# First strip pair of the second block's feed-forwards: multiplied before the root, with ScalarE's and VectorE's order behind it rearranged

## What was changed

- TensorE multiplies the first strip pair with x g, without r. The rounded part and the rest of x g are made tile by tile in the seam (ScalarE `fold` and VectorE `fold_add` with a gain; in q0 `x_rest` in `seam`). The statistics stand between the pair's tiles: after the sixth tile, or in q0 one statistic after each tile. The second strip follows the first with a lag of three tiles. The filler matmuls there go.
- VectorE multiplies the pair's two results by r (`first_pair`); ScalarE takes Silu of the first (`first_gate`), VectorE multiplies (`first_up`).
- Third and fourth strip both get buffers of their own (`LH`, `LL`) and are split ahead of the root; they are multiplied tile by tile together (`next_two`) on x g r, which overwrites x g, a tile at a time, when the second strip has used it (`lead_used`).
- The four input sums move from GpSimd to VectorE (`t_sum`), and VectorE's and ScalarE's order behind it is written anew, half-blocks of weights between the last tiles. Pair 2 uses the `acc` banks.
- In q1 and q3 SyncE issues the loads of the first two pair strips (`extra`) earlier, between the loads of the output projection; in q0 GpSimd's first weight sums wait for the seam's sixth tile.

The core of it, VectorE:

```diff
-                third_lo()
+                slot[0] += 4
+                lead_lo(0)
+                lead_lo(1)
                 wait_r()
                 x_norm(0)
-                x_norm(4)
-                for k in range(4):
-                    x_lo(k)
...
-                plain_up(0)
-                split_lo()
+                x_norm(1)
+                for t in range(KT):
+                    x_lo(t)
+                    if t + 2 < KT:
+                        x_norm(t + 2)
+                    if 4 <= t < KT - 1:
+                        lo_block()
+                first_pair()
+                t_sum(0)
+                t_sum(1)
                 lo_block()
+                first_up()
+                t_lo(1)
+                t_lo(0)
+                t_sum(2)
+                f_lo(0)
+                second_up()
                 lo_block()
-                f_lo(0)
-                for a in range(4):
-                    t_lo(a)
-                plain_up(1)
+                t_lo(2)
+                t_sum(3)
                 lo_block()
-                lo_block()
+                t_lo(3)
                 f_lo(1)
                 for j, (a, b, _, _) in enumerate(CHUNKS2):
-                    lo_block()
+                    if j:
+                        lo_block()
                     for n in range(a, b + 1):
                         c11(n)
-                        lo_block()
+                        if n > PLAIN2:
+                            lo_block()
+                def first_pair():
                     dve.wait_ge(strip_done, data.up(2))
+                    link(nc.vector.tensor_tensor(like(GS[:, :], TALL), view(acc[0], TALL), like(rB[:, :], TALL), ALU.mult), evacuated, ev)
+                    link(nc.vector.tensor_tensor(like(US[:, :], TALL), view(acc[1], TALL), like(rB[:, :], TALL), ALU.mult), evacuated, ev)
```

ScalarE, behind the root:

```diff
+                for i in range(KT):
+                    x_hi(i)
+                    if 3 <= i < KT - 1:
+                        hi_block()
                 nc.scalar.preload_act_table(ACT.Silu)
-                plain_gate(0)
-                split_hi()
+                first_gate()
+                t_hi(0)
+                t_hi(1)
+                act.wait_ge(prod_ready, prod.up())
+                ev.up()
+                f_hi(0)
+                p1(PLAIN2)
+                second_gate()
                 hi_block()
                 hi_block()
...
+                t_hi(2)
+                u2(PLAIN2)
                 wait_evacuated(2)
                 f_hi(1)
+                t_hi(3)
                 for j, (a, b, _, _) in enumerate(CHUNKS2):
...
                     for n in range(a, b + 1):
-                        hi_block()
+                        if n > PLAIN2:
+                            hi_block()
                         g1(n)
-                        u2(n)
+                        if n > PLAIN2:
+                            u2(n)
                         hi_block()
```

TensorE:

```diff
+                    strip_ready()
+                    for n in range(KT):
+                        pe.wait_ge(xl_ready, xlr.up())
+                        tile(0, n)
+                        if n == lag:
+                            strip_ready()
+                        if n >= lag:
+                            tile(1, n - lag)
+                        if q == 0 and n:
+                            x_stat(n - 1, TALL)
+                        if q and n == 5:
+                            fold_stats()
+                    if q == 0:
+                        x_stat(KT - 1, TALL)
+                    for n in range(KT - lag, KT):
+                        tile(1, n)
...
-                fold_stats(4, 8)
                 ffn2(2 * i + 1)
```

More of the change, by code:

```diff
@@ L81 @@
 NPAIR2 = FT - PLAIN2
-ORDER8 = (0, 4, 1, 5, 2, 6, 3, 7)
 SLOTS_F = 9
@@ L604, in _ @@
                 strips(first, IN2, w0 - first)
-                strips(first + IN2, MERGE2 + KT, w0 - first)
+                strips(first + IN2, MERGE2 + 2, w0 - first)
+                sp.wait_ge(prod_ready, LAYERS * FT + KT * (i + 1) + 2 * i + 1)
+                for k in range(2):
+                    sp.dma_start(extra[k][:, :], weights[w0 + IN2 + MERGE2 + KT + 4 + k]).then_inc(ring_in[k], 16)
+                strips(first + IN2 + MERGE2 + 2, KT - 2, w0 - first)
                 ffn2_strips(2 * i + 1, first + IN2 + MERGE2 + KT, w0 + IN2 + MERGE2 + KT)
@@ L949, in third_hi @@
                 act.wait_ge(staged[p], stg[p].up(16))
[L950 removed]
+                nc.scalar.copy(LH[k][:, :], stage[p][:, :]).then_inc(hi_ready, 1)
             def ffn2(q, gains=None):
[L953 removed]
+                first, base, nxt = free.now() - 4, NB2 * q, [0]
                 p0 = first % 2
@@ L1298, in layer2 @@
                 logs_and_exps()
-                for c in range(KT - 1):
+                for c in range(KT):
                     split_hi()
                     wait_evacuated()
-                    fold(c)
-                wait_evacuated()
-                fold(KT - 1)
-                split_hi()
-                third_hi()
+                    fold(c, gain2(i, 2, c))
+                lead_hi(0)
+                lead_hi(1)
                 token_scale()
-                ffn2(2 * i + 1)
+                ffn2(2 * i + 1, (lambda m: gain2(i + 1, 0, m)) if i + 1 < LAYERS else None)
             logs_and_exps()
@@ L1736, in layer1 @@
                     store_y(Yf, c, 3)
-                last = now_layer[0] == LAYERS - 1
-                seam(Yf, [gain1(3, m) for m in range(KT)], None if last else [gain1(0, m, 1) for m in range(KT)])
+                post = [gain1(3, m) for m in range(KT)]
+                if now_layer[0] == LAYERS - 1:
+                    dve.wait_ge(x_in_sem, 32 + 16 * LAYERS)
+                    seam(Yf, post, [gain2(0, 0, m) for m in range(KT)], TALL)
+                else:
+                    seam(Yf, post, [gain1(0, m, 1) for m in range(KT)])
             folds = [0]
@@ L2437, in ffn2 @@
                     pool.wait_ge(blk_lo, NB2 * (q - 1) + PLACE2["S4", FT - 1] + 1)
-                s_sums(PLAIN2)
-                pool.wait_ge(xl_ready, 2 * KT * LAYERS + (3 * KT + 8) * (q // 2) + (2 * KT + 4) * (q % 2) + KT)
-                t_sums()
-                for n in range(PLAIN2 + 1, FT):
+                else:
+                    pool.wait_ge(xl_ready, 2 * KT * LAYERS + KT - 2)
+                for n in range(PLAIN2, FT):
                     s_sums(n)
@@ L2466, in _, with multiply @@
             mm = nc.tensor.matmul
-            def multiply(parts, start=True, stop=True, per_tile=None, split=None):
-                sh, sl = split or (whi[strip[0] % 2], wlo[strip[0] % 2])
+            def multiply(parts, start=True, stop=True, per_tile=None):
+                p = strip[0] % 2
                 strip[0] += 1
@@ L2969, in ffn2 @@
                 first_two()
-                ev.up()
-                slot[0] += 1
-                multiply([([(k, xh, xl, k) for k in range(KT)], M[:, 2:4, :], TALL)], split=(W3H, W3L))
-                project(TALL)
-                pe.wait_ge(evacuated, ev.now() + 1)
-                xlr.up(4)
+                next_two()
+                xl0 = xlr.up(4) - 4
+                pe.wait_ge(evacuated, ev.now())
                 for j, (first, last, _, _) in enumerate(CHUNKS2):
@@ L3330, in layer2 @@
                 i = now_layer[0]
-                if i:
-                    fold_stats(2, 7)
-                else:
-                    for m in range(KT):
-                        x_stat(m, TALL)
-                    busy(7)
                 ffn2(2 * i)
```

172 lines of the change are left out of this document (88 added, 84 removed).

## What the kernel has to compute

```
def rmsnorm(x, g):
    y = x * rsqrt(mean(x * x, axis=-1) + EPS)
    return y * g

def swiglu(x, w_gate, w_up, w_down):            # 1024 -> 2816 -> 1024
    return (silu(x @ w_gate) * (x @ w_up)) @ w_down

for l in range(2):
    h = h + 0.5 * swiglu(rmsnorm(h, g[l, 0]), gate[l, 0], up[l, 0], down[l, 0])
    h = h + mixer(rmsnorm(h, g[l, 1]), ...)
    h = h + 0.5 * swiglu(rmsnorm(h, g[l, 2]), gate[l, 1], up[l, 1], down[l, 1])
return rmsnorm(h, final_norm)
```

## The kernel as it stood

| | |
|---|---|
| time, median of 3 runs | 3768.78 us (3767.61 to 3772.61) |
| profiled execution | 3774.64 us |
| its span, first to last instruction | 3772.7 us |
| mean granted TensorE clock | 0.991 |
| busy: TensorE, VectorE, ScalarE, GpSimd | 3700.5, 2463.1, 1563.5, 800.2 us |
| chain that ended last | TensorE 87%, issue 5%, VectorE 4%, GpSimd 2%, ScalarE 1% |

### Its profile

How to read it: one execution, slowest core, us unless ns; L and a number is a source line. 1 busy time by engine, 2 the same in 40 slices (tenths; PEclk the granted TensorE clock), 3 DMA queues, 4 the chain that set the end, 5 groups by cost and what they waited for, 6 DMA issues and landing times.

```text
span 3772.7 us, 64110 instructions
## 1 busy us (share of the span) xinstructions
PE 3700.5 (98%) x24764; PEld 3356.0 (89%) x24764; DVE 2463.1 (65%) x3356; ACT 1563.5 (41%) x2643; POOL 800.2 (21%) x663
## 2 busy tenths in 40 slices
PE   8999999999999999999999999999999999999998
PEld 5777888677788889999998999999999999899998
DVE  4667763666776386774447586779667435759667
ACT  3544332354433254454233454445445313445444
POOL 1111110111111043330002053335322000305332
PEclk9999999999999999999999999999999999999999
DMA  3122223212222222322110232332233212022223
GB/s 115 46 68 78 94 97 103 82 43 71 74 97 96 101 84 96 107 90 88 57 62 23 73 99 96 104 105 86 98 101 105 68 51 68 12 96 90 93 99 107
DMA packets 106052, 313.32 MB, mean 83 GB/s; under 512 B 29920, under 2 KB 30048, under 8 KB 105536
## 3 DMA queue, kind: packets, MB, share of 16 engines
q1 hardware_dynamic: 105232, 304.60, 24.6%
q0 software_dynamic: 560, 5.09, 0.4%
HBM read 307.48 MB, written 2.10 MB: 82 GB/s over the span
## 4 chain that ended last, share of the span: by engine, by line
PE 87%; issue 5%; DVE 4%; POOL 2%; ACT 1%; DMA 0%; SPq 0%; DVEq 0%; POOLq 0%; ACTq 0%
PE acc L2483 35%; PE misc L2944 21%; PE acc L2965 14%; PE acc L2576 3%; PE misc L3307 1%; PE acc L2921 1%; PE acc L3289 1%; DVE w_lo L1771 1%; PE misc L2483 1%; PE acc L3021 1%; PE misc L3123 1%; POOL probs_hi L2307 1%; PE acc L2559 1%; PE misc L2502 1%; PE misc L3112 1%
## 5 line engine op out<-in xcount | busy, mean ns | idle before, releaser
L633 ACT CAST w_hi<-stage 128x1024 fp32r<-128x1024 f32 x308 | 321.8, 1045 | 793.0 <-PE acc L2483 663.9
L2483 PE MATMUL acc<-x_hi,w_hi 128*128 128x264 f32 (+1 forms) x2048 | 573.7, 331 | 4.3 <-DVE w_lo L1340 2.9
L2483 PE MATMUL acc<-x_lo,w_hi 128*128 128x264 f32 (+1 forms) x2048 | 569.2, 329 | 0.0
L2483 PE MATMUL acc<-x_hi,w_lo 128*128 128x264 f32 (+1 forms) x2048 | 567.3, 328 | 0.0
L1340 DVE TENSOR_TENSOR w_lo<-stage,w_hi 128x1024 fp32r<-128x1024 f32 x308 | 418.1, 1357 | 195.4 <-ACT w_hi L633 186.4
L1771 DVE TENSOR_TENSOR w_lo<-stage,w_hi 128x512 fp32r<-128x512 f32 (+1 forms) x432 | 389.9, 905 | 153.5 <-ACT w_hi L967 150.3
L967 ACT CAST w_hi<-stage 128x512 fp32r<-128x512 f32 (+1 forms) x432 | 261.0, 605 | 338.9 <-PE acc L2965 293.8
L2483 PEld LDWEIGHTS acc<-x_hi,w_hi 128*128 128x128 f32 x2048 | 348.9, 192 | 48.4 <-issue 9.5
L2483 PEld LDWEIGHTS acc<-x_lo,w_hi 128*128 128x128 f32 x2048 | 347.9, 191 | 33.3
L2483 PEld LDWEIGHTS acc<-x_hi,w_lo 128*128 128x128 f32 x2048 | 347.8, 191 | 32.7
L2944 PE MATMUL misc<-t_hi,w_hi 128*128 128x264 f32 x1280 | 367.1, 287 | 5.6 <-ACT p_part L988 3.3
(11 more groups left out here) (403 smaller groups left out, 8279.0 us busy)
## 6 DMA issues: line engine op xcount, KB each, us to landing
stage<-weights SPq DMA_DIRECT2D x568, 512.0 KB, 3.3
rotary_decay<-tables POOLq DMA_DIRECT2D x2, 2048.0 KB, 8.5
x<-x_in SPq DMA_DIRECT2D x4, 512.0 KB, 7.5
lse_rows<-lse_columns SPq DMA_DIRECT2D x128, 0.5 KB, 2.0
out<-x SPq DMA_DIRECT2D x8, 256.0 KB, 2.1
rotary_masks<-tables SPq DMA_DIRECT2D x2, 784.0 KB, 5.0
params<-params SPq DMA_DIRECT2D x2, 279.0 KB, 3.7
consts<-consts POOLq DMA_DIRECT2D x1, 529.0 KB, 4.7
```

The source lines that it names most:

```text
L633: nc.scalar.copy(whi[p][:, :], stage[p][:, :]).then_inc(hi_ready, 1)
L2483: ins = mm(ps[:, b, 0:tn], ww, act_[:, kt, t0:t0 + tn], start=start and n == 0 and q == 0, stop=stop and n == last and q == 2)
```

## Forecast, written ahead of the run

VectorE was taken to bound the four feed-forward starts, though TensorE is busy 98% of the span. Later roots less shorter VectorE work sum to +14.0 us, 3782.8 on the median of 3768.78; own range 3773 to 3792, whole range 3764 to 3795.

## On the chip

Slower: a run takes 0.58% more time than it did.

The changed kernel takes 3795.02 us (median of 4 runs, 3792.56 to 3799.47) against 3769.78 (3767.61 to 3772.61): ratio 1.0058, 95% interval 1.0045 to 1.0070. It is slower, by 25.2 us between these medians; 14.0 were forecast. The quotient of the two medians is 1.0067, still inside the interval. Its profiled execution took 3793.77 us, span 3791.9, and lies 19.1 above the profiled execution of before.

What follows compares the result with a forecast made beforehand.

Steps and rivals of the forecast that it cites:

- What sets the start: In the four feed-forward starts VectorE, not TensorE, sets the pace; its work from root to pair 3 takes 40.1 us.
- Rival (a): TensorE sets the pace in the four feed-forward starts: total 37 us faster, 3732 us; chance 0.06.
- Part 1: In the four starts statistics stand behind strip tiles, so the root comes 5.3, 4.2, 6.4 and 4.1 us later.
- Part 2: VectorE's work from root to pair 3's second-product addition: 34.0 us plus waits, 40.1 against 41.6, 1.5 shorter per start.
- A t sum: Each of four input sums new on VectorE per start, 1056 wide: 1.19 us, taken from t_lo.
- the new wait for Silu and split: In pair 2 VectorE waits for ScalarE's Silu and its split of block A22: 1.2 us, bounds 0 and 2.0.
- The lock: VectorE and GpSimd exclude each other on SBUF operands: five GpSimd weight sums hold VectorE 3.9 us per start.
- rival (b): GpSimd's sums cost VectorE nothing in the starts: 3.9 us less each, 15.6 in all, 3767, no change; chance 0.20.
- The move of the input sums: Moving the four input sums per start from GpSimd to VectorE is neutral: 4.8 us added, 4.5 of hold-up saved.
- Rival (c): TensorE's clock halves after its gaps in pair 2, costing 2.5 us per start, 10 in all: 3793; chance 0.12.
- Edits at nothing: Copies without the root, earlier weight loads, two more buffers and removed filler cost nothing; uncovered, 0.75 us per copy, 3 per load.
- The sum: The four starts cost +3.8, +2.7, +4.9 and +2.6, together +14.0 us: 3788.6 on the profiled execution, 3782.8 on the median.

Runs made afterwards that it cites:

- the early root: Changed kernel with the statistics, and so the root, earlier in the last three feed-forward starts, fourth strip's split behind the root; ratio 1.0021 to the kernel before.
- the input sums on GpSimd: Changed kernel with the four input sums back on GpSimd, ahead of its weight sums of pair 3; ratio 1.0059 to the kernel before.
- the filler 10, 8, 8: Changed kernel with 10, 8 and 8 filler matmul calls in TensorE's three gaps of pair 2; ratio 1.0053 to the kernel before.
- the combined version: Changed kernel with the root earlier in all four starts and ScalarE's splits of blocks A22 and S4 ahead of the Silu; ratio 0.9996 to the kernel before.
- the short sums: Changed kernel with GpSimd's four weight sums of pair 3 one column wide instead of 512; ratio 1.0008 to the kernel before.
- the filler: Changed kernel with fewer filler matmul calls, 8, 7 and 5, in TensorE's three gaps of pair 2; ratio 1.0044 to the kernel before.

## Afterwards

### Why the prediction was right, and where its sizes were off

The way and the mechanism came as forecast; the size did not in full. The measured median, 3795.02 us, lies above the forecast's own range (3773 to 3792) and at the upper end of the whole one (3795).

**What sets the start: right.** VectorE's list from the root to c11 of pair 3 was forecast at 40.1 us; it is 38.8 to 40.6 in eight starts of two profiles, 40.0 on the mean. "The root comes later, the list gets little shorter" is what happened, and the early root shows that the one is paid for by the other, nearly microsecond for microsecond. c11 of pair 3 came at T0 + 51.3 in q1 (50 forecast). Rival (a), TensorE sets the pace, is out: TensorE started its model work at T0 and then waited 7 us in pair 2 of q1. (Its terms add up to 37.0, not 37.6; nothing hangs on it.)

**Part 1: two of four.** q2 +6.4 (forecast 6.4, with a wait of 1.5 for the second strip's split that took 1.41) and q3 +4.0 (4.1) came as worked out. q1 +5.2 (4.2): ScalarE's split of the fourth strip waited 4.84 us for its load and stands ahead of the root's logarithm, which I had not listed; in the second profile the load was earlier and q1 has +4.4. q0 +7.6 (5.3) is the mis-sized term. From the first scaling (1325.87) to the root it took 27.1 us; I had taken layer 1's 23.9 and 1.0 for wider tiles. In the rows TensorE idles 2.21 us ahead of the seam's first tile and runs the second slower (0.64 us for two matmuls instead of 0.40), and a square waits 3.44 us for the statistic of an earlier tile, which stands behind that tile's matmuls. So every later square comes late. Layer 1's seam, from which the term was taken, had a granted clock of 1.00 throughout; here it is 0.51 from 6 to 12 us behind the first scaling. More than half of the 2.2 us missed is the clock: the input sums on GpSimd and the filler 10, 8, 8 left this seam as it was, had a clock of 0.87 and 0.85 there by chance, and came to the root after 25.8 and 25.9 us. Without the second strip it was 24.9 at 0.60 and, in the combined version, 23.4 at 1.00. Why the clock falls in one execution and not in another stays open: TensorE's wait of 2.21 us ahead of the first tile is the same in all of them. How the rest divides between the wider tiles, the two buffers for squares and GpSimd's sums was not separated.

**Part 2: the terms.** A t sum took 1.26 (1.19 taken from t_lo), a product with the root 0.70 (0.71), the new wait for Silu and split 1.00 (1.2). The lock, 3.9, is 3.6 by the short sums, which left out pair 3's four. In q1 five of GpSimd's operations begin in the list ahead of the last half-block, as counted (four for pair 3, the first for pair 4), but the delay lies in three rows, of 2.0, 1.1 and 0.75 us, and not in five equal parts. So rival (b) is out.

**The move of the input sums** was counted as neutral. On GpSimd they make the list 1.3 us longer. The Trainium skill, "Perfetto Trace Analysis", section "Optimizing Scalar/DVE Operations", has both halves: handing work over may make sense when VectorE is saturated, and the shared port may undo it. Here the second half holds and goes past zero.

**Rival (c)** was right in its mechanism and wrong in its price. The clock falls in pair 2 of q1 to q3 (0.90 to 0.93 over the start in the first profile; in the second q2 kept 1.00), as the Trainium skill, "TensorE: Matmul & The Clock Gate", section "HAM oscillation", describes it between groups of matmuls. I priced it at 2.5 us per start; the filler shows 0.5 to 0.7 in two of them, because what VectorE then waits for TensorE and ScalarE it mostly saves on the half-block that GpSimd would otherwise have held. I had looked for the clock in pair 2 only, and in q0 it cost more in the seam. That (c)'s 3793 us lies closest to the measured time is chance.

**Edits at nothing:** from c11 of pair 3 of q1 to T0 of q2 it takes 321.6 us as before (321.7). Ahead of q1 and q3 VectorE's first of the last eight updates comes 40.7 us before T0 in both kernels, and TensorE has no wait from there to T0. So the copies without the root cost nothing, and the early loads show no cost there.

**The sum.** +14.0 forecast, +16.3 measured in the starts (15.9 to 16.6 by the second profiles): the roots of q0 and q1 +3.2, the lists -0.8. The times differ by more, ratios 1.0058 and 1.0056, some 21 to 25 us. Across all kernels the ratio follows the sum of the starts within about 6 us; where the 5 us or more of the changed kernel lie that its starts don't hold stays open. Outside the starts the two profiles of the changed kernel take 3569.1 and 3565.4 us and those of the kernel before 3566.2 and 3565.6, so they don't show them, and the stretches with the mixers vary by 8 us with the clock from one profile to the next. And 3782.8 was counted from a median of 3768.78 that the kernel before did not hold: its later medians are 2 to 8 us higher.

### What to carry to other kernels

Feeding the busiest engine earlier was worth nothing here while another engine's ordered list set when the next stage opens: find that list, and see first what the change does to its starting point. Here statistics put behind useful work delayed the root by 4 to 8 us; put ahead of it, as soon as their inputs are there, they gave 10 back in three starts. Elementwise work handed to GpSimd cost a bound VectorE more than it saved, so it belongs where VectorE is idle.
